# Attention's values product: two halves side by side as one stationary tile, their sum made in SBUF

## The chip, the cores and the metric

One Trainium2 chip (trn2), 8 cores. Each core runs the same program on its own 256 of the 2048 tokens, and the cores exchange nothing. The metric is the device time of the slowest core in microseconds.

## What is computed

One layer of a hybrid block on 2048 tokens of width 2048, all in float32. RMSNorm, one projection into q, k, v, two gates and a pooling input; sliding-window attention (16 query heads, 2 key and value heads, head size 64) beside a multi-scale pooling; both are gated by silu, projected, added to the input and normed again. The part at hand is the product of probabilities and values:

```python
p = jax.nn.softmax(jnp.concatenate([s_meta, s_band, sink_col], axis=-1), axis=-1)
p_meta = p[..., :N_META].astype(v.dtype)      # 16 meta tokens
p_band = p[..., N_META:-1].astype(v.dtype)    # 128 keys: the chunk before and the own chunk of 64
out_r = (jnp.einsum('bckgqm,bmkd->bcqkgd', p_meta, vm)
         + jnp.einsum('bckgqs,bcskd->bcqkgd', p_band, v_band))
...
mix = jnp.concatenate([a * jax.nn.silu(g_attn), p * jax.nn.silu(g_pool)], axis=-1)
```

## The kernel before

**Numbers in two parts.** TensorE multiplies in a reduced float32 format. So each operand is split: ScalarE copies the high part (`x_h`), VectorE subtracts it from the original (`x_l`), and a product is the sum of low times high, high times high and high times low (`parts`, L1065 to L1067). The weights go this way in 102 units of 128x1024 values: a DMA of SyncE's queue brings `raw`, ScalarE writes `wh` (L510), VectorE `wl` (L768), and TensorE uses both. Four slots hold split weights, so the splits run at most three units ahead of TensorE.

**Order.** Every engine walks through the same list of units n by a loop of its own and does the other work at numbers written out by hand, in the order of the statements in that loop. TensorE does it behind unit n (`between`). Units 20 to 35 are the gates of the attention, 36 to 52 the pooling inputs u with the pooling weights at 49, 53 to 69 the other gates with pooling weights at 59, and 70 to 101 the output projection.

**Attention** works on four windows c of 64 queries and two value heads v, eight groups (c, v), each with four pairs of heads. `scores(c)` comes at units 30, 36, 44 and 53. On VectorE `maxima(c)` (L911) follow one unit later, on ScalarE the exponentials (L632), on VectorE at +3 `sums(c)` with the reciprocal (L925), and on GpSimd the division `divide(c)` in two operations (L481), one per v. `probs(c, v)` (L1246 and L1248, at scores + 5 + 3v) transposes the probabilities on TensorE: 128 band keys to PSUM bank 5, 16 meta keys to bank 6. One unit later ScalarE copies `pm` and `p_h` and copies `pm` once more to another row (`probs_high`), and VectorE writes the low parts `pm` (L930) and `p_l` (L932, `probs_low`). `attend(c, v)` (at scores + 8 + 3v: units 38, 41, 44, 47, 52, 55, 61 and 64) multiplies by the values. When both v are done, `attended(c)` (L954) multiplies the result by half of the silu gate into `mixed`; the next window's first product waits for it.

**The product before.** A pair of heads shall come to rest in the upper and lower 64 of 128 PSUM partitions (a = 0, 1). The values lie in `v_h` and `v_l` with 64 zero columns on either side, so that a slice of 128 columns is [v, 0] or [0, v]. For each a there are three matmuls over the band and one over the meta rows (`vm`, with the parts stacked in 96 rows), each over the 256 columns of that half. All eight go into one half of bank 7. Eight matmuls make one group.

**Pooling, in the same stretch.** VectorE evacuates u (L873), GpSimd adds shifted copies (L472), VectorE makes `dif` (L889), ScalarE its high part and VectorE its low part. Gate tiles are evacuated by L877 and L880, then tanh on ScalarE (L653) and the silu steps on VectorE.

Of the kernel before, what the change touches and what calls it, by code (L numbers as in the profile page):

```python
# [17 lines left out]
F32 = mybir.dt.float32  # L18
# [8 lines left out]
P = 128  # L27
# [170 lines left out]
def build(nc, x_t, x_halo_t, x_own, weights, gain, sinks, pool_scale, fgain, rope_c, ident_c, mask_c, out):  # L198
    ctx = ExitStack()
    with ctx:  # L200
# [3 lines left out]
        def sem(name):  # L204
            return ctx.enter_context(nc.semaphore(name))
# [64 lines left out]
        VCOLS = (2 * KVH + 1) * DH  # L270
        v_h = sb("v_h", [P, WINDOWS, VCOLS], F32R)
        v_l = sb("v_l", [P, WINDOWS, VCOLS], F32R)
        vm = sb("vm", [96, VCOLS], F32R)
# [45 lines left out]
        p_tp, pm_hi, pt_hi, pt_lo, pv_done, pv_evac = (  # L319
            sem("p_tp"), sem("pm_hi"), sem("pt_hi"), sem("pt_lo"), sem("pv_done"), sem("pv_evac"))  # L320
# [37 lines left out]
        def v_blocks(ap):  # L358

            return ap[..., DH:VCOLS].rearrange("p w (v d) -> p w v d", v=KVH)[..., 0:DH]  # L360

        def pad_v(v, first):

            return v[:].rearrange("p (t c) d -> p t c d", c=2)[:, :, first, :]

        def meta_v(v, row):

            return v[row:row + META, DH:VCOLS].rearrange("p (v d) -> p v d", v=KVH)[:, :, 0:DH]
# [63 lines left out]
        def _(pool):  # L432
# [17 lines left out]
            for z in (v_h, v_l, vm, pm):  # L450
                nc.gpsimd.memset(z[:].bitcast(F32), 0.0).then_inc(zeroed, 1)
# [56 lines left out]
        def _(act):  # L508
# [85 lines left out]
            def values_high():  # L594
                act.wait_ge(zeroed, 7)
                act.wait_ge(v_moved, 2)
                v_tok = kv_tok[:, :, KVH * DH:KV_COLS]
                copy(v_blocks(pad_v(v_h, 0)), v_raw[:].rearrange("p t (v d) -> p t v d", v=KVH)).then_inc(v_hi, 1)
                copy(v_blocks(pad_v(v_h, 1)), v_tok[:, 1:1 + TILES, :].rearrange("p t (v d) -> p t v d", v=KVH)
                     ).then_inc(v_hi, 1)  # L600
                for r in (0, 32):
                    copy(meta_v(vm, r), heads(v_tok[0:META, 0, :], KVH)).then_inc(v_hi, 1)
# [43 lines left out]

            def gate_tanh(j):
                act.wait_ge(f_evac, FEATURE_NO["gate", j] + 1)
                if j >= 2:

                    act.wait_ge(g_silu, j - 1)
                src = mixed[:, j, :] if j < A_TILES else gate[:, j % 2, :]
                nc.scalar.activation(tanh[:, j % 2, :], src, ACT.Tanh, scale=0.5).then_inc(g_tanh, 1)  # L653

            def attention_high(t):

                act.wait_ge(s_done, WINDOWS)
                act.wait_ge(pv_evac, 2 * (t + 1))
                copy(mix_h[:, 0:PAIRS, ts(t, P)], mixed[:, 0:PAIRS, ts(t, P)]).then_inc(att_hi, 1)
# [25 lines left out]
            for n in range(UNITS):  # L685
# [36 lines left out]
                for c in range(WINDOWS):  # L722
                    if n == SCORES_AT[c] + 1:
                        exponentials(c)
                    for v in range(KVH):
                        if n == PROBS_AT[c, v] + 1:
                            probs_high(c, v)
# [29 lines left out]
        def _(dve):  # L757
# [84 lines left out]
            def values_low():  # L842
                dve.wait_ge(v_hi, 4)
                v_tok = kv_tok[:, :, KVH * DH:KV_COLS]
                tt(v_blocks(pad_v(v_l, 0)), v_raw[:].rearrange("p t (v d) -> p t v d", v=KVH),
                   v_blocks(pad_v(v_h, 0)).bitcast(F32), ALU.subtract)
                tt(v_blocks(pad_v(v_l, 1)), v_tok[:, 1:1 + TILES, :].rearrange("p t (v d) -> p t v d", v=KVH),
                   v_blocks(pad_v(v_h, 1)).bitcast(F32), ALU.subtract).then_inc(v_lo, 1)
                tt(meta_v(vm, 64), heads(v_tok[0:META, 0, :], KVH), meta_v(vm, 0).bitcast(F32), ALU.subtract
                   ).then_inc(v_lo, 1)  # L850
# [97 lines left out]

            def attended(c):

                dve.wait_ge(pv_done, KVH * (c + 1))
                dve.wait_ge(g_silu, A_TILES)
                m = mixed[:, 0:PAIRS, ts(c, CHUNK)]
                stt(m, heads(ps[:, 7, :], PAIRS), 0.5, m, ALU.mult, ALU.mult).then_inc(pv_evac, 1)  # L954
# [24 lines left out]
            for n in range(UNITS):  # L979
# [41 lines left out]
                for c in range(WINDOWS):  # L1021
                    if n == PV_AT[c]:
                        attended(c)
# [37 lines left out]
        def _(pe):  # L1061
# [189 lines left out]
            def attend(c, v):  # L1251
# [6 lines left out]
                if v == 0 and c > 0:  # L1258
                    pe.wait_ge(pv_evac, c)
                o = ps[:, 7, PPK * CHUNK * v:PPK * CHUNK * (v + 1)]  # L1260
                for a in range(2):
                    lo = 2 * DH * v + DH * (1 - a)
                    cols = slice(lo, lo + 2 * DH)

                    def half(p, rows=P):
                        return p[0:rows, :].rearrange("p (j a c) -> p j a c", a=2, c=CHUNK)[:, :, a, :]
                    parts(o, v_h[:, c, cols], v_l[:, c, cols], half(p_h), half(p_l), a == 0, False)
                    last = mm(o, vm[:, cols], half(pm, 96), start=False, stop=a == 1)
                last.then_inc(pv_done, 1)
# [156 lines left out]
```

## Time and profile before

| | |
|---|---|
| median of 2 runs | 340.15 us (339.88 to 340.41) |
| the profiled execution's own time | 339.64 us |
| its span, first to last instruction | 337.7 us (335.8 to 337.7 over the cores) |
| granted TensorE clock, mean | 0.990 to 0.995 of full speed |
| TensorE matmul busy | 324.0 us, 96% |
| VectorE busy | 236.6 us, 70% |
| ScalarE busy | 185.5 us, 55% |
| GpSimd busy | 61.3 us, 18% |

The page shows one execution on the slowest core. Line numbers are those of the kernel file, and L510 is a helper, the copy of ScalarE, which many steps use. In a timeline a line is: start, duration, engine, line, operation, output<-inputs with partitions x elements, count, and in brackets the idle time before it with what ended it. Matmuls are pipelined and their recorded durations overlap, so the distance of two starts says how long one holds the engine. Operations of VectorE and ScalarE also overlap their successor by about 0.1 us at the end.

### The profile page before, as it was taken

The numbers are of one execution on the slowest core, as the hardware profiler recorded it, in microseconds if no ns is written. First come the engines' busy times: TensorE is split into PE (matmuls) and PEld (weight loads), VectorE is DVE, ScalarE is ACT, GpSimd is POOL, SyncE is SP. The second block draws the span as 40 slices with busy tenths as digits, with TensorE's granted clock in tenths as the row PEclk, the third lists the DMA queues.
The fourth block names the chain that finished last, engine by engine and source line by source line (L and its number), as shares of the span: only waits on it lengthen the run. The fifth ranks groups of instructions, "written<-read, shape, count | busy, mean of one in ns | idle before, by whom it ended". The sixth has DMA issues, their size and how long they took to land.

```text
span 337.6 us, 5129 instructions; the slowest of 8 cores (335.8 to 337.7 us)
## 1 busy us (share of the span) xinstructions
PE 324.0 (96%) x1969; PEld 288.0 (85%) x1969; DVE 236.6 (70%) x333; ACT 185.5 (55%) x337; POOL 61.3 (18%) x59
## 2 busy tenths in 40 slices
PE   7999999999999999999999999999999999999980
PEld 4889888888888899999999989888888888888880
DVE  1777996659998794488695859988965555555611
ACT  3778974491935760926837375765544362355411
POOL 0000768500000020042184402000000030030300
PEclk9999999999999999999999999999999999999995
DMA  7999895034769573264443534658767857747055
GB/s 172 286 326 346 274 323 170 2 112 137 246 190 262 187 240 124 64 166 160 148 152 127 187 124 126 206 168 297 197 197 237 216 166 194 233 133 250 0 124 124
DMA packets 20056, 62.42 MB, mean 185 GB/s; under 512 B 2752, under 2 KB 3520, under 8 KB 19904
## 3 DMA queue, kind: packets, MB, share of 16 engines
q1 hardware_dynamic: 19888, 62.10, 60.4%
q8 instruction: 15, 0.25, 0.3%
q14 instruction: 9, 0.07, 0.1%
q10 hardware_dynamic: 144, 0.01, 0.0%
HBM read 60.00 MB, written 2.10 MB: 184 GB/s over the span
## 4 chain that ended last, share of the span: by engine, by line
PE 38%; DMA 12%; DVE 11%; ACT 6%; issue 6%; ACTq 0%; POOLq 0%; POOL 0%; DVEq 0%
PE ps L1146 14%; DMA raw<-in_weights 12%; PE ps L1147 7%; DVE wl L768 5%; PE ps L1065 4%; PE ps L1066 4%; PE ps L1067 4%; ACT xw_h L510 2%; ACT wh L510 2%; DVE xw_l L768 2%; PE ps L1235 1%; PE ps L1234 1%; PE ps L1248 1%; PE ps L1246 1%; ACT prob L632 1%
## 5 line engine op out<-in xcount | busy, mean ns | idle before, releaser
L768 DVE TENSOR_TENSOR wl<-raw,wh 128x1024 fp32r<-128x1024 f32 x71 | 93.2, 1320 | 44.1 <-ACT wh L510 43.8
L510 ACT ACTIVATE wh<-raw 128x1024 fp32r<-128x1024 f32 (+1 forms) x77 | 77.7, 1025 | 38.1 <-DMA raw<-in_weights 26.9
L1146 PE MATMUL ps<-act,wh 128*128 128x512 f32 x256 | 90.6, 397 | 0.3 <-DVE mixed L880 0.3
L1147 PE MATMUL ps<-act,wl 128*128 128x256 f32 x256 | 71.8, 280 | 0.0
L1146 PEld LDWEIGHTS ps<-act,wh 128*128 128x128 f32 x256 | 48.0, 188 | 11.5 <-issue 0.5
L1147 PEld LDWEIGHTS ps<-act,wl 128*128 128x128 f32 x256 | 48.4, 189 | 0.0
L1065 PE MATMUL ps<-act,wl 128*128 128x258 f32 (+3 forms) x128 | 36.7, 287 | 0.0
L1067 PE MATMUL ps<-act,wh 128*128 128x258 f32 (+3 forms) x128 | 36.2, 283 | 0.0
L1066 PE MATMUL ps<-act,wh 128*128 128x258 f32 (+3 forms) x128 | 36.2, 283 | 0.0
L768 DVE TENSOR_TENSOR xw_l<-raw,xw_h 128x1024 fp32r<-128x1024 f32 x16 | 19.6, 1226 | 17.6 <-ACT xw_h L510 17.5
L510 ACT ACTIVATE xw_h<-raw 128x1024 fp32r<-128x1024 f32 x16 | 17.0, 1060 | 20.6 <-DMA raw<-in_weights 20.6
L498 POOL TENSOR_TENSOR h<-h,fg 128x512 f32<-128x512 f32 x6 | 7.7, 1302 | 105.3 <-ACT h_squares L671 105.3
L1065 PE MATMUL ps<-xw_h,mix_l 128*128 128x512 f32 (+1 forms) x72 | 26.4, 367 | 0.2 <-DVE xw_l L768 0.2
L1066 PE MATMUL ps<-xw_h,mix_h 128*128 128x512 f32 (+1 forms) x72 | 26.3, 366 | 0.0
L1067 PE MATMUL ps<-wl,mix_h 128*128 128x512 f32 (+1 forms) x72 | 26.3, 366 | 0.0
L1066 PE MATMUL ps<-wh,mix_h 128*128 128x512 f32 (+1 forms) x72 | 26.3, 366 | 0.0
L1067 PE MATMUL ps<-xw_l,mix_h 128*128 128x512 f32 (+1 forms) x72 | 26.3, 365 | 0.0
L1065 PE MATMUL ps<-wh,mix_l 128*128 128x512 f32 (+1 forms) x72 | 26.3, 365 | 0.0
L481 POOL TENSOR_TENSOR prob<-prob,stat 128x576 f32<-128x576 f32 x8 | 11.5, 1454 | 74.8 <-DVE stat L925 74.8
L1065 PEld LDWEIGHTS ps<-act,wl 128*128 128x128 f32 x128 | 24.1, 188 | 0.1
L1066 PEld LDWEIGHTS ps<-act,wh 128*128 128x128 f32 x128 | 24.1, 188 | 0.0
L1067 PEld LDWEIGHTS ps<-act,wh 128*128 128x128 f32 x128 | 24.1, 188 | 0.0
(163 smaller groups left out, 651.6 us busy)
## 6 DMA issues: line engine op xcount, KB each, us to landing
raw<-in_weights SPq DMA_DIRECT2D x87, 512.0 KB, 4.4
h<-in_weights SPq DMA_DIRECT2D x11, 512.0 KB, 11.7
h<-in_x_own SPq DMA_DIRECT2D x4, 512.0 KB, 5.5
out<-h SPq DMA_DIRECT2D x8, 256.0 KB, 4.4
raw<-in_weights SPq DMA_DIRECT2D x6, 256.0 KB, 6.3
xt<-in_x_t SPq DMA_DIRECT2D x6, 256.0 KB, 15.0
halo_t<-in_x_halo_t SPq DMA_DIRECT2D x4, 256.0 KB, 14.1
fg<-in_fgain SPq DMA_DIRECT2D x1, 1024.0 KB, 5.9
```

The lines of the kernel that those rows point to most:

```text
L481: nc.gpsimd.tensor_tensor(prob[:, js, :], prob[:, js, :], stat[:, c % 2, 5, js].unsqueeze(2).broadcast_to([P, PPK, KEYS]), ALU.mult).then_ ...
L498: nc.gpsimd.tensor_tensor(h[:, t, ts(c, BANK)], h[:, t, ts(c, BANK)], fg[:, ts(c, BANK)], ALU.mult).then_inc(h_gain, 1)
L510: return nc.scalar.activation(dst, src, ACT.Copy, scale=scale)
L632: nc.scalar.activation(prob[:, j, :], ps[:, 2 + j // 3, KEYS * (j % 3):KEYS * (j % 3 + 1)], ACT.Exp, scale=DH ** -0.5, bias=st[:, 1, j:j + ...
L768: tt(split_slot(n, wl, xw_l), raw_buf(n), split_slot(n, wh, xw_h).bitcast(F32), ALU.subtract).then_inc(w_low, 1)
L1065: mm(out_ap, x_l, y_h, start=first, stop=False)
L1066: mm(out_ap, x_h, y_h, start=False, stop=False)
L1067: return mm(out_ap, x_h, y_l, start=False, stop=last)
L1146: mm(ps[:, bank, :], w_h, act[:, k, :, HALO:COLS], start=k == 0, stop=False)
L1147: return mm(ps[:, bank, 0:TOK], w_l, act_h[:, k, HALO:COLS], start=False, stop=k == KT - 1)
L1234: mm(o, q, kwin_h[:, c, j // PPK, :], start=True, stop=False)
L1235: last = mm(o, q, kwin_l[:, c, j // PPK, :], start=False, stop=True)
```

## The change

The zero padding goes. `vv` holds per window and value head three blocks of 64 columns: low part, high part, zeros. The stationary tile of the first matmul is [low, high] and is multiplied with all 512 columns of `p_h`; that of the second is [high, zeros], multiplied with `p_l`; the third is the meta tile [v, zeros] with `pm`. So all heads of the group land in one whole bank: partitions 0 to 63 hold high*p_l, low*p_h and the meta part, partitions 64 to 127 hold high*p_h. The two halves must be added. ScalarE copies the upper half to `att_h` in SBUF (`attended_high`), and VectorE adds the halves in two operations, one per a, of 64x256 elements into `att` (`attended_sum`). Both stand one unit behind `attend`, ScalarE's ahead of `probs_high` of the next group, VectorE's behind `probs_low` and `sums` of the same unit and ahead of `attended`. `attended(c)` now reads `att` in SBUF. As each group fills bank 7, every `attend` but the first waits for the sums of the group before it. GpSimd clears less: 512 columns of `vv`, 256 of `vm`, and `pm`.

```diff
@@ -267,10 +267,10 @@
         kwin_l = sb("kwin_l", [P, WINDOWS, KVH, KEYS], F32R)
-        VCOLS = (2 * KVH + 1) * DH
-        v_h = sb("v_h", [P, WINDOWS, VCOLS], F32R)
-        v_l = sb("v_l", [P, WINDOWS, VCOLS], F32R)
-        vm = sb("vm", [96, VCOLS], F32R)
+        vv = sb("vv", [P, WINDOWS, KVH, 3, DH], F32R)
+        vm = sb("vm", [96, KVH, 2, DH], F32R)
+        att_h = sb("att_h", [DH, PPK * P])
+        att = sb("att", [P, PAIRS, CHUNK])
         prob = sb("prob", [P, PAIRS, KEYS])
         p_h = sb("p_h", [P, PPK * P], F32R)
         p_l = sb("p_l", [P, PPK * P], F32R)
...
@@ -447,8 +448,8 @@
                     first = halo_t[:, 0:HALO_STEP, :] if i == 1 else halo_sum[:]
                     nc.gpsimd.tensor_tensor(halo_sum[:], first, halo_t[:, ts(i, HALO_STEP), :], ALU.add
                                             ).then_inc(x_sums, 1)
-            for z in (v_h, v_l, vm, pm):
-                nc.gpsimd.memset(z[:].bitcast(F32), 0.0).then_inc(zeroed, 1)
+            for z in (vv[:, :, :, 2, :], vm[:], pm[:]):
+                nc.gpsimd.memset(z.bitcast(F32), 0.0).then_inc(zeroed, 1)
             pool.wait_ge(zeroed, 1)
             pool.wait_ge(x_ms, 1)
...
@@ -644,6 +645,14 @@
                 act.wait_ge(pm_hi, 2 * n + 1)
                 copy(pm[64:64 + META, :], pm[0:META, :].bitcast(F32)).then_inc(pm_hi, 1)
+            def attended_high(c, v):
+                n = c * KVH + v
+                act.wait_ge(pv_done, n + 1)
+                if n > 0:
+
+                    act.wait_ge(pv_sum, 2 * n)
+                copy(att_h[:], ps[DH:P, 7, :]).then_inc(pv_moved, 1)
+
             def gate_tanh(j):
                 act.wait_ge(f_evac, FEATURE_NO["gate", j] + 1)
                 if j >= 2:
@@ -655,7 +664,7 @@
             def attention_high(t):
                 act.wait_ge(s_done, WINDOWS)
-                act.wait_ge(pv_evac, 2 * (t + 1))
+                act.wait_ge(pv_gated, 2 * (t + 1))
                 copy(mix_h[:, 0:PAIRS, ts(t, P)], mixed[:, 0:PAIRS, ts(t, P)]).then_inc(att_hi, 1)
             def pool_mix_high(j):
@@ -723,6 +732,9 @@
                     if n == SCORES_AT[c] + 1:
                         exponentials(c)
                     for v in range(KVH):
+                        if n == ATTEND_AT[c, v] + 1:
+                            attended_high(c, v)
+                    for v in range(KVH):
                         if n == PROBS_AT[c, v] + 1:
                             probs_high(c, v)
                 for j in range(GATES):
...
@@ -946,12 +957,23 @@
                 dve.wait_ge(mix_hi, j - A_TILES + 1)
                 tt(mix_l[:, j, :], mixed[:, j, :], mix_h[:, j, :].bitcast(F32), ALU.subtract).then_inc(mix_lo, 1)
+            def attended_sum(c, v):
+                n = c * KVH + v
+                dve.wait_ge(pv_done, n + 1)
+                dve.wait_ge(pv_moved, n + 1)
+                if v == 0 and c > 0:
+
+                    dve.wait_ge(pv_gated, c)
+                for a in range(2):
+                    tt(att[DH * a:DH * (a + 1), PPK * v:PPK * (v + 1), :], head_half(ps[0:DH, 7, :], a),
+                       head_half(att_h[:], a), ALU.add).then_inc(pv_sum, 1)
+
             def attended(c):
-                dve.wait_ge(pv_done, KVH * (c + 1))
+                dve.wait_ge(pv_sum, 2 * KVH * (c + 1))
                 dve.wait_ge(g_silu, A_TILES)
                 m = mixed[:, 0:PAIRS, ts(c, CHUNK)]
-                stt(m, heads(ps[:, 7, :], PAIRS), 0.5, m, ALU.mult, ALU.mult).then_inc(pv_evac, 1)
+                stt(m, att[:], 0.5, m, ALU.mult, ALU.mult).then_inc(pv_gated, 1)
             def attention_low(t):
                 dve.wait_ge(att_hi, t + 1)
@@ -1019,6 +1041,9 @@
                     if j >= A_TILES and n == GATE_END[j] + 4:
                         pool_mix_low(j)
                 for c in range(WINDOWS):
+                    for v in range(KVH):
+                        if n == ATTEND_AT[c, v] + 1:
+                            attended_sum(c, v)
                     if n == PV_AT[c]:
                         attended(c)
                 for t in range(TILES):
@@ -1255,18 +1280,12 @@
                 pe.wait_ge(pm_hi, 2 * n + 2)
                 if n == 0:
                     pe.wait_ge(v_lo, 2)
-                if v == 0 and c > 0:
-                    pe.wait_ge(pv_evac, c)
-                o = ps[:, 7, PPK * CHUNK * v:PPK * CHUNK * (v + 1)]
-                for a in range(2):
-                    lo = 2 * DH * v + DH * (1 - a)
-                    cols = slice(lo, lo + 2 * DH)
-
-                    def half(p, rows=P):
-                        return p[0:rows, :].rearrange("p (j a c) -> p j a c", a=2, c=CHUNK)[:, :, a, :]
-                    parts(o, v_h[:, c, cols], v_l[:, c, cols], half(p_h), half(p_l), a == 0, False)
-                    last = mm(o, vm[:, cols], half(pm, 96), start=False, stop=a == 1)
-                last.then_inc(pv_done, 1)
+                if n > 0:
+                    pe.wait_ge(pv_sum, 2 * n)
+                o = ps[:, 7, :]
+                mm(o, vv[:, c, v, 0:2, :].rearrange("p s d -> p (s d)"), p_h[:], start=True, stop=False)
+                mm(o, vv[:, c, v, 1:3, :].rearrange("p s d -> p (s d)"), p_l[:], start=False, stop=False)
+                mm(o, vm[:, v, :, :].rearrange("p s d -> p (s d)"), pm[:], start=False, stop=True).then_inc(pv_done, 1)
             def between(n):
```

## Rows read from the trace of the kernel before

**Rows 1.** Part 1 of the page, busy time of each engine.

```profile
PE 324.0 (96%) x1969; PEld 288.0 (85%) x1969; DVE 236.6 (70%) x333; ACT 185.5 (55%) x337; POOL 61.3 (18%) x59
```

**Rows 2.** Waits of TensorE in the whole span: line, releaser, us, times, longest.

```profile
PE ps L1091 <- ACT wh L510: 1.2, 1, 1.2
...
PE ps L1065 <- DVE mixed L954: 0.5, 1, 0.5
```

**Rows 3.** Timeline of TensorE around the first group: start us, us, line, operands.

```profile
133.90 0.28 PE L1065 MATMUL ps<-p_h,v_l 128*128 128x256 f32 x1
...
134.85 0.60 PE L1246 MATMUL ps<-ident,prob 128*128 128x128 f32 x4
```

**Rows 4.** Timeline of TensorE, consecutive gate matmuls of 512 and 256 columns.

```profile
225.23 0.40 PE L1146 MATMUL ps<-act,wh 128*128 128x512 f32 x1
225.47 0.28 PE L1147 MATMUL ps<-act,wl 128*128 128x256 f32 x1
```

**Rows 5.** Groups by line and form: the nearest rows to the added operations.

```profile
L510 ACT ACTIVATE p_h<-ps 128x512 fp32r<-128x512 f32 x8 | 4.6, 571 | 0.0
...
L873 DVE TENSOR_TENSOR u_buf<-ps,rstd_row 128x258 f32<-128x258 f32 x2 | 0.8, 396 | 0.0
```

**Rows 6.** Timeline of VectorE, then GpSimd, 143 to 149 us.

```profile
144.08 0.38 DVE L873 TENSOR_TENSOR u_buf<-ps,rstd_row 128x258 f32<-128x258 f32 x1
144.37 2.10 DVE L768 TENSOR_TENSOR wl<-raw,wh 128x1024 fp32r<-128x1024 f32 x1
146.39 1.37 DVE L889 SCALAR_TENSOR_TENSOR dif<-s_a,u_buf 128x256 f32<-128x256 f32 x1
...
144.24 3.23 POOL L481 TENSOR_TENSOR prob<-prob,stat 128x576 f32<-128x576 f32 x2 [11.44 <-DVE stat L925]
```

**Rows 7.** Timeline of VectorE and TensorE up to the one late group.

```profile
154.22 0.69 DVE L932 TENSOR_TENSOR p_l<-ps,p_h 128x512 fp32r<-128x512 f32 x1
154.82 0.68 DVE L954 SCALAR_TENSOR_TENSOR mixed<-ps,mixed 128x512 f32<-128x512 f32 x1
155.73 1.22 DVE L768 TENSOR_TENSOR wl<-raw,wh 128x1024 fp32r<-128x1024 f32 x1 [0.23 <-ACT wh L510]
...
155.65 0.35 PE L1065 MATMUL ps<-p_h,v_l 128*128 128x256 f32 x1 [0.54 <-DVE mixed L954]
```

**Rows 8.** Timeline of VectorE, 159 to 167 us.

```profile
159.51 1.49 DVE L911 TENSOR_REDUCE stat<-ps 128x3 f32<-128x432 f32 x3 [0.41 <-PE ps L1235]
...
166.21 1.23 DVE L768 TENSOR_TENSOR wl<-raw,wh 128x1024 fp32r<-128x1024 f32 x1 [1.52 <-ACT wh L510]
```

**Rows 9.** Timeline of VectorE and ScalarE, 172 to 182 us.

```profile
175.02 0.68 DVE L954 SCALAR_TENSOR_TENSOR mixed<-ps,mixed 128x512 f32<-128x512 f32 x1
...
179.01 0.42 DVE L889 SCALAR_TENSOR_TENSOR dif<-s_a,u_buf 128x256 f32<-128x256 f32 x1 [0.51 <-POOL s_a L472]
...
172.19 1.06 ACT L510 ACTIVATE wh<-raw 128x1024 fp32r<-128x1024 f32 x1 [2.07 <-PE ps L1067]
```

**Rows 10.** Timeline of VectorE, GpSimd and TensorE, 190 to 216 us.

```profile
192.66 1.48 DVE L911 TENSOR_REDUCE stat<-ps 128x3 f32<-128x432 f32 x3
...
203.72 0.20 DVE L925 RECIPROCAL stat<-stat 128x8 f32<-128x8 f32 x1
...
213.87 0.69 DVE L932 TENSOR_TENSOR p_l<-ps,p_h 128x512 fp32r<-128x512 f32 x1
...
204.00 2.50 POOL L481 TENSOR_TENSOR prob<-prob,stat 128x576 f32<-128x576 f32 x2 [10.57 <-DVE stat L925]
...
205.86 0.60 PE L1246 MATMUL ps<-ident,prob 128*128 128x128 f32 x4
...
215.25 0.28 PE L1065 MATMUL ps<-p_h,v_l 128*128 128x256 f32 x1
```

**Rows 11.** Timeline of GpSimd after the buffers are cleared.

```profile
64.52 1.71 POOL L455 TENSOR_TENSOR nrm<-nrm,half_c 128x3 f32<-128x3 f32 x1 [2.57 <-DVE nrm L784]
```

**Rows 12.** Busy time in stretches at the end; the 1.00 or 0.56 is the granted clock.

```profile
331.00:337.70 6.70, 0.00 (x0) 0.00 (x0) 1.15 (x2) 1.33 (x2) 0.00 (x0) 0.56 0.65 157
```

More of the change, by code:

```diff
@@ L318, in build @@
             sem("s_done"), sem("s_chain"), sem("max_ready"), sem("exp_done"), sem("r_ready"), sem("p_norm"))
-        p_tp, pm_hi, pt_hi, pt_lo, pv_done, pv_evac = (
-            sem("p_tp"), sem("pm_hi"), sem("pt_hi"), sem("pt_lo"), sem("pv_done"), sem("pv_evac"))
+        p_tp, pm_hi, pt_hi, pt_lo, pv_done, pv_moved, pv_sum, pv_gated = (
+            sem("p_tp"), sem("pm_hi"), sem("pt_hi"), sem("pt_lo"), sem("pv_done"), sem("pv_moved"), sem("pv_sum"),
+            sem("pv_gated"))
         g_tanh, g_silu, att_hi, att_lo, mix_f, mix_hi, mix_lo = (
@@ L356, in pool_tile_sums, with v_part, meta_v, head_half @@
             return sum(i // 2 + 1 for i in range(j + 1))
[L358 to L368, printed above, removed]
+        def v_part(first, part):
+            return vv[:].rearrange("p (t c) v s d -> p t c v s d", c=2)[:, :, first, :, part, :]
+        def meta_v(row):
+            return vm[row:row + META, :, 0, :]
+        def head_half(ap, i):
+            return ap.rearrange("p (j a c) -> p j a c", a=2, c=CHUNK)[:, :, i, :]
         def key_parts(kwin):
@@ L594, in values_high @@
             def values_high():
-                act.wait_ge(zeroed, 7)
+                act.wait_ge(zeroed, 6)
                 act.wait_ge(v_moved, 2)
                 v_tok = kv_tok[:, :, KVH * DH:KV_COLS]
-                copy(v_blocks(pad_v(v_h, 0)), v_raw[:].rearrange("p t (v d) -> p t v d", v=KVH)).then_inc(v_hi, 1)
-                copy(v_blocks(pad_v(v_h, 1)), v_tok[:, 1:1 + TILES, :].rearrange("p t (v d) -> p t v d", v=KVH)
+                copy(v_part(0, 1), v_raw[:].rearrange("p t (v d) -> p t v d", v=KVH)).then_inc(v_hi, 1)
+                copy(v_part(1, 1), v_tok[:, 1:1 + TILES, :].rearrange("p t (v d) -> p t v d", v=KVH)
                      ).then_inc(v_hi, 1)
                 for r in (0, 32):
-                    copy(meta_v(vm, r), heads(v_tok[0:META, 0, :], KVH)).then_inc(v_hi, 1)
+                    copy(meta_v(r), heads(v_tok[0:META, 0, :], KVH)).then_inc(v_hi, 1)
             def keys_high():
@@ L844, in values_low @@
                 v_tok = kv_tok[:, :, KVH * DH:KV_COLS]
[L845 to L850, printed above, removed]
+                tt(v_part(0, 0), v_raw[:].rearrange("p t (v d) -> p t v d", v=KVH), v_part(0, 1).bitcast(F32),
+                   ALU.subtract)
+                tt(v_part(1, 0), v_tok[:, 1:1 + TILES, :].rearrange("p t (v d) -> p t v d", v=KVH),
+                   v_part(1, 1).bitcast(F32), ALU.subtract).then_inc(v_lo, 1)
+                tt(meta_v(64), heads(v_tok[0:META, 0, :], KVH), meta_v(0).bitcast(F32), ALU.subtract).then_inc(v_lo, 1)
             def keys_low():
```

## The prediction

> **What bounds the kernel now.** The page's busy times come first: TensorE is busy for 324.0 of 337.6 us, VectorE for 70% and ScalarE for 55% of the span [rows 1]. That looks like a kernel that gains whatever is taken from TensorE. But the share is an average, so the waits of TensorE come next: in the whole middle of the kernel there is one, 0.5 us, of a values product for VectorE's gating of the window before it (L954) [rows 2]. One short wait says that the other engines are just in time there, not that they are far ahead. How far ahead is read from the timelines of VectorE and ScalarE between 134 and 216 us, the stage with the eight groups of the attention (four windows c, two value heads v).
>
> There the two engines hand work to each other without a pause that they could lose: ScalarE makes a high part, VectorE subtracts it, the next high part needs that. Only three of their idle spells are ended from outside: VectorE waits 0.41 us for the scores [rows 8], ScalarE 2.07 us for a free weight slot, and VectorE 0.51 us for GpSimd's window sums [rows 9]. I call this the vector chain. TensorE waits for it at three kinds of places: `attend` needs the low parts p_l, `probs` needs GpSimd's division, which starts right behind the reciprocal of L925, and weight units need `wl`. The margins before the change: the group (1, 0) is already late by the wait above [rows 7]. For `probs(3, 0)` GpSimd's first of two divisions ends at 204.00 + 1.25 = 205.25, and TensorE comes at 205.86, a margin of about 0.5. For `attend(3, 0)` p_l ends at 213.87 + 0.69 = 214.56, and TensorE comes at 215.25, a margin of 0.6 with some 0.1 for the signal [rows 10].
>
> **What is taken from TensorE.** A group was eight matmuls of 256 columns. From its first to the next work is 134.85 - 133.90 = 0.95 us, 0.12 each [rows 3]. In the gate products a 512-column matmul holds TensorE for 225.47 - 225.23 = 0.24 us [rows 4]. Its recorded 0.40 is a pipelined duration, so I take the distance of starts. Three of them are 0.71. Each group saves 0.24, and the eight save 1.9 us. That is the most that the change can bring, 0.6%.
>
> **What is added.** ScalarE gets a copy of 64x512 from PSUM per group. The nearest row is the copy of 128x512 into p_h, 0.571 [rows 5]. ScalarE starts the next operation about 0.1 before the recorded end, so I take 0.48, with 0.57 as the upper bound and 0.45 as the lower. VectorE gets two additions of 64x256 per group, one input in PSUM and one in SBUF. The nearest row is `u_buf`, 128x258 with the same kinds of inputs, 0.396 [rows 5]; the operation behind it starts 144.37 - 144.08 = 0.29 later [rows 6]. Bounds for the pair are 0.58 and 0.84, and I take 0.66. In all, 3.8 us go to ScalarE and 5.3 to VectorE. The gating multiply keeps its size, 0.68. Its first input moves from PSUM to SBUF, and that matters where GpSimd works: with both inputs in SBUF a `wl` takes 2.10 beside GpSimd's division [rows 6] and 1.22 without [rows 7], and `dif` takes 1.37 [rows 6] against 0.42 [rows 9], while `u_buf` with one input in PSUM keeps its 0.38 [rows 6]. The Trainium skill (SBUF — State Buffer, Who interferes with whom) has the rule for this: a VectorE instruction with two SBUF inputs is fully blocked by a GpSimd instruction that reads SBUF, one with a single SBUF input is not. The rows agree. By it the additions are never blocked, and the gating multiply now can be.
>
> The buffers cleared on GpSimd shrink. That is hidden: GpSimd is idle for 2.57 us before its next step, waiting for VectorE [rows 11]. The splits of the values keep their shapes. SyncE's queue is not changed; its loads follow the weight splits and come as much later as these, and the waits below are reached before a load is.
>
> **The vector chain with the additions.** I follow how much later it runs than before.
>
> It starts 0.24 earlier, because ScalarE's exponentials of window 1 wait for TensorE behind group (0, 0). The additions of (0, 0) come right behind the reciprocal, when GpSimd begins to divide. `wl` and `dif` behind them were blocked by GpSimd anyway (0.88 and 0.95 over their free times) [rows 6, 7, 9], so the additions fill time that was lost and cost nothing on the chain. They do hold `attend(0, 1)`: it needs p_l, made just ahead of the reciprocal, and now the additions behind it, 0.66 more. TensorE's first two savings, 0.5, are gone there.
>
> Copy (0, 1) stands ahead of the copies of group (1, 0) on ScalarE: +0.48. The chain is 0.24 late. TensorE is released in `attend(1, 0)` by the additions (0.66) in place of the gating (0.60): start 155.65 becomes about 155.95 [rows 7]. The gating then comes on top: 0.24 + 0.66 less the 0.23 that VectorE idled there, +0.6 [rows 7].
>
> Group (1, 0): only ScalarE's copy counts, since VectorE idled 1.52 for ScalarE there [rows 8] and its additions fit in. +0.48 makes +1.1.
>
> Group (1, 1): additions 0.66; the gating, now blocked by GpSimd's window sums, and the changed turns behind it, 0.7 (bounds: 0, and one gating more, 0.68, rounded up); less the 0.51 that VectorE idled for GpSimd [rows 9]. The chain is +2.0. ScalarE's wait of 2.07 swallows its copy.
>
> Group (2, 0): copy 0.48 and additions 0.66, both straight ahead of the maxima (L911) of window 3 and so of its exponentials and reciprocal: +3.1. GpSimd's first division ends at 205.25 + 3.1 = 208.35. TensorE starts `probs(3, 0)` at 208.5 in place of 205.86, 2.6 later [rows 10].
>
> Group (2, 1): additions 0.66 and 0.4 for a gating blocked by the second division make +4.1. p_l of (3, 0) ends at 214.56 + 4.1 = 218.7, and TensorE starts `attend(3, 0)` at 218.8 in place of 215.25, 3.55 later [rows 10].
>
> Behind that the margins are wide, and only the last two groups' savings are kept: 3.55 - 0.49 = +3.1 us at the end. The sum is 339.64 (the profiled execution's own time; 337.7 is its span) + 3.1 = 342.7. That execution lies 0.5 below the median of the runs, 340.15; on the median the change gives 343.2 us.
>
> The low bound takes the additions at 0.58 and the two blocked gatings at nothing, 0.7 + 0.4 less, and 0.08 less at four places: +1.7. The high one takes 0.84 at four places, 0.57 for the three copies, and 0.6 if the additions of (0, 0) are not hidden: 3.1 + 0.7 + 0.3 + 0.6 = +4.7.
>
> **Rivals.**
> *The saving is kept.* If the vector chain has slack that I read as work, TensorE stays the bound. For it speaks the 96% [rows 1] and that only one product waited [rows 2]. Against it are margins of half a microsecond. It loses the two first savings at most: 340.15 - 1.9 to - 1.4, 338.2 to 338.8. Chance 0.13.
> *Half and half.* The additions are partly absorbed, up to twice the margins; the end lies between 338.8 and 341.8. Chance 0.2.
> *Slower: the clock.* The new idle spells of TensorE, about 2.6 us at 205.9 and 0.7 some 10 us later, are longer than any that it had in its work: its longest wait was 1.2 [rows 2]. The only fallen clock of the trace stands at the end, 0.56 in a stretch in which TensorE does nothing for 6.7 us [rows 12]. The Trainium skill (TensorE: Matmul & The Clock Gate, What's actually happening) says that the slow state is the default and activity releases it; whether 2.6 us is enough idleness no row shows. If the clock fell to its lower level (1.2 for 2.4 GHz) behind that spell, each us of matmul work would cost one more: a unit is 24 matmuls of 0.12 [rows 3], so 3 to 6 us if it lasts for one or two units, 346 to 349. It decides from the first idle spell after which the granted clock falls. Chance 0.06.
> *My forecast*, 341.8 to 344.9, has 0.61.
>
> **How the numbers follow.** The range that is to hold 8 in 10 takes the forecast and most of the second rival: 339.4 to 345.0. A change of 2% is 6.8 us, about what a measurement of this kernel can tell from no change. The saving can't reach it (1.9 us), so faster gets 0.01. Slower needs 347, which only the upper part of the clock rival reaches: 0.03. The rest, 0.96, is within 2%, and inside it I expect slightly slower, by about 0.9%.
>
> **What would show it.** In the profile of the changed kernel: three matmuls of 512 columns per group, starts 0.24 apart; ScalarE's new copy near 0.57 and VectorE's additions near 0.4 each; `attend(0, 1)` waiting for the additions (0, 0); a wait of about 0.8 before `attend(1, 0)`; a wait of 2 to 3 us at `probs(3, 0)` for GpSimd and a smaller one at `attend(3, 0)` for VectorE. TensorE's busy time is down by up to 2 us and its waits are up by some 5. I am wrong if those two late waits are missing, or if the additions take much less than 0.29 each.

## The result, and the profile after

The changed kernel takes 1.0205 times as long as the one before (95% interval 1.0177 to 1.0232): about 7 us more, where the prediction had 3. Its median is 347.1 us, against 340.15, and the profiled execution 346.1. Its cores span 340.0 to 344.3 us; before they lay within 335.8 to 337.7. In some executions the cores of a die ran at a lower mean clock and took longer; all ratios, medians and profiles here leave those out.

Part 1 of the page after. Beside [rows 1] TensorE's busy time has hardly changed, and its share has fallen from 96 to 94%: the busy time doesn't tell what happened.

```profile
PE 324.6 (94%) x1929; PEld 284.6 (83%) x1929; DVE 241.6 (70%) x349; ACT 191.6 (56%) x345; POOL 58.6 (17%) x58
```

The waits of TensorE after, on the slowest core (us in total, times, longest). Before there was one in this stage [rows 2]:

```profile
PE ps L1090 <- DVE xw_l L780: 2.1, 2, 1.8
PE ps L1271 <- POOL prob L482: 2.1, 1, 2.1
PE ps L1286 <- DVE att L968: 1.7, 2, 1.1
...
PE ps L1090 <- DVE wl L780: 0.9, 1, 0.9
...
PE ps L1286 <- DVE p_l L943: 0.4, 1, 0.4
```

The timeline of TensorE after, at the first group and at four later places. A group is three matmuls, 0.23 apart, and takes 133.99 - 133.29 = 0.70 us (0.95 in [rows 3]). The saving is there. Then come the waits:

```profile
133.29 0.39 PE L1286 MATMUL ps<-p_h,vv 128*128 128x512 f32 x1
133.52 0.39 PE L1287 MATMUL ps<-p_l,vv 128*128 128x512 f32 x1
133.75 0.40 PE L1288 MATMUL ps<-pm,vm 96*128 96x512 f32 x1
133.99 0.60 PE L1271 MATMUL ps<-ident,prob 128*128 128x128 f32 x4
...
144.20 0.47 PE L1286 MATMUL ps<-p_h,vv 128*128 128x512 f32 x1 [0.58 <-DVE att L968]
...
155.76 0.47 PE L1286 MATMUL ps<-p_h,vv 128*128 128x512 f32 x1 [1.10 <-DVE att L968]
...
208.96 0.66 PE L1271 MATMUL ps<-ident,prob 128*128 128x128 f32 x4 [2.09 <-POOL prob L482]
...
219.25 0.50 PE L1286 MATMUL ps<-p_h,vv 128*128 128x512 f32 x1 [0.35 <-DVE p_l L943]
```

Core by core the starts differ by an offset from the beginning of the kernel, so I count from the first values product. `attend(1, 0)` came after 155.65 - 133.90 = 21.75 us before [rows 3, 7] and after 155.76 - 133.29 = 22.47 now, `probs(3, 0)` after 71.96 and now 75.67, `attend(3, 0)` after 81.35 and now 85.96 [rows 3, 10]. TensorE loses 0.7, then 3.7, then 4.6 us.

**Two stages.** A is from the first values product to the first matmul of the output projection, B from there to the last matmul. The rows of before, then of after; the last line of each is ScalarE's split of the last weight unit:

```profile
240.44 0.39 PE L1065 MATMUL ps<-wh,mix_l 128*128 128x512 f32 x1
...
328.78 0.28 PE L1067 MATMUL ps<-xw_l,mix_h 128*128 128x256 f32 x1
...
313.50 1.06 ACT L510 ACTIVATE xw_h<-raw 128x1024 fp32r<-128x1024 f32 x1 [1.91 <-DMA raw<-in_weights]
```

```profile
244.79 0.50 PE L1090 MATMUL ps<-wh,mix_l 128*128 128x512 f32 x1
...
322.31 0.50 PE L1090 MATMUL ps<-xw_h,mix_l 128*128 128x512 f32 x1 [1.82 <-DVE xw_l L780]
...
335.20 0.28 PE L1092 MATMUL ps<-xw_l,mix_h 128*128 128x256 f32 x1
...
319.94 1.06 ACT L511 ACTIVATE xw_h<-raw 128x1024 fp32r<-128x1024 f32 x1 [2.63 <-DMA raw<-in_weights]
```

Before, A = 240.44 - 133.90 = 106.54 and B = 328.78 - 240.44 = 88.34. After, A = 244.79 - 133.29 = 111.50 and B = 335.20 - 244.79 = 90.41. All eight cores, from the same rows of each:

| | A, us | B, us, by core |
|---|---|---|
| before | 106.5 to 106.6 | 88.3 87.6 87.6 87.6 87.6 87.6 88.1 87.6 |
| after | 110.9 to 111.5 | 88.6 88.7 88.8 89.5 89.9 87.7 89.4 90.4 |

So the loss has two parts: 4.3 to 5.0 us in the attention's stage, on every core, and up to 2.8 us in the output projection, on some. The prediction had the first, at 3.1, and not the second. With the first alone the time would be 340.15 + 4.3 to 5.0, an estimate of 344.4 to 345.2; the second brings it to 347.

### The profile page after: what moved, and what is told of

It reads as the page before. It is cut to its first block, busy times and chain, and to the rows that moved or that the text cites. A ratio compares the mean times of both kernels' runs of the same rounds, so it can differ in the third digit from the quotient of the medians.

```text
span 344.3 us, 5087 instructions; the slowest of 8 cores (340.0 to 344.3 us)
## 1 busy us (share of the span) xinstructions
PE 324.6 (94%) x1929; PEld 284.6 (83%) x1929; DVE 241.6 (70%) x349; ACT 191.6 (56%) x345; POOL 58.6 (17%) x58
## 4 chain that ended last, share of the span: by engine, by line
DVE 21%; PE 15%; ACT 13%; DMA 13%; issue 11%; ACTq 0%; POOLq 0%; POOL 0%; DVEq 0%
DMA raw<-in_weights 13%; DVE wl L780 9%; PE ps L1171 7%; ACT wh L511 5%; PE ps L1172 3%; ACT prob L633 2%; ACT xw_h L511 2%; DVE xw_l L780 2%; ACT pm L511 1%; DVE att L968 1%; DVE dif L900 1%; DVE gate L888 1%; PE ps L1090 1%; PE ps L1092 1%; PE ps L1091 1%
## 5 line engine op out<-in xcount | busy, mean ns | idle before, releaser
L780 DVE TENSOR_TENSOR wl<-raw,wh 128x1024 fp32r<-128x1024 f32 x71 | 91.7, 1297 | 45.5 <-ACT wh L511 45.4
L1172 PE MATMUL ps<-act,wl 128*128 128x256 f32 x256 | 71.5, 279 | 0.0
```

Of the source, the lines that this page charges most:

```text
L780: tt(split_slot(n, wl, xw_l), raw_buf(n), split_slot(n, wh, xw_h).bitcast(F32), ALU.subtract).then_inc(w_low, 1)
L1172: return mm(ps[:, bank, 0:TOK], w_l, act_h[:, k, HALO:COLS], start=False, stop=k == KT - 1)
```

## The experiments

**The matmuls alone, and the additions alone.** First the calls of `attended_high` and `attended_sum` are taken out and the gating reads PSUM again:

```diff
-                        if n == ATTEND_AT[c, v] + 1:
-                            attended_high(c, v)
...
-                        if n == ATTEND_AT[c, v] + 1:
-                            attended_sum(c, v)
...
-                if n > 0:
-                    pe.wait_ge(pv_sum, 2 * n)
+                if v == 0 and c > 0:
+                    pe.wait_ge(pv_gated, c)
```

> The changed kernel without ScalarE's copy and VectorE's additions: only the three matmuls of 512 columns per group are left. The two halves are not added and each window's second group overwrites its first, so that part of the attention is left out. Gating reads PSUM as in the kernel before. Measured by stages: A is from the first values product to the first matmul of the output projection (106.55 us before on every core, 110.9 to 111.5 after), B is from there to the last matmul (87.6 us before on six cores, up to 90.4 after). Theory (the additions cost, the matmuls save): A is 106.55 - 1.7 = 104.9, B 87.6 to 88, the time 0.995 of before, about 339.2. Rival (the new matmul form itself, or its 512-column output bank, costs): A stays at 106.5 or above and the time is not below before.

Measured: ratio 0.9966 (0.9936 to 0.9996), A = 105.0 to 105.3. TensorE's saving is real and worth 0.3% where nothing is paid for it. The waits of TensorE on the slowest core:

```profile
PE ps L1084 <- DVE xw_l L777: 1.2, 1, 1.2
...
PE ps L1265 <- POOL prob L482: 0.7, 2, 0.4
PE ps L1280 <- DVE mixed L973: 0.5, 1, 0.5
```

B was 87.6 on four cores and up to 89.4 on the others, which the expectation did not have. I come back to it below.

Then the additions stay and the products go back to eight matmuls of 256 columns:

```diff
-                mm(o, vv[:, c, v, 0:2, :].rearrange("p s d -> p (s d)"), p_h[:], start=True, stop=False)
...
+                for a in range(2):
+                    mm(oa, lo_hi, half(p_h), start=True, stop=False)
+                    mm(oa, hi_0, half(p_h), start=False, stop=False)
+                    mm(oa, hi_0, half(p_l), start=False, stop=False)
+                    last = mm(oa, vm[:, v, :, :].rearrange("p s d -> p (s d)"), half(pm, 96), start=False, stop=True)
```

> The changed kernel with its copies and additions, but with eight matmuls of 256 columns per group as before (0.95 us per group instead of 0.71; one product per half is added twice, so the numbers are not those of the attention). Theory: the chain through ScalarE and VectorE sets the pace, so TensorE's longer groups cost only where they start the chain and behind its last late point: A = 110.9 + 0.24 + 0.5 = 111.6, the whole time 0.5 to 1 above the changed kernel. Rival (TensorE's saving is fully in the changed kernel's time): A rises by 8 x 0.24 = 1.9 to 112.8.

Measured: A = 111.3 to 112.0, ratio 1.0167 (1.0098 to 1.0236). A is 0.5 above the changed kernel in the mean of the eight cores (111.7 against 111.2); the whole saving would have been 1.9. So in the changed kernel about three quarters of TensorE's saving are lost in waits. The whole time can't show this 0.5, since B differs more from one execution to the next.

**Which of the two additions.** First ScalarE's copy is left out, and VectorE adds a buffer of zeros:

```diff
-                        if n == ATTEND_AT[c, v] + 1:
-                            attended_high(c, v)
...
-                dve.wait_ge(pv_moved, n + 1)
```

> The changed kernel without ScalarE's copies: VectorE adds a buffer of zeros in SBUF to the lower half, so the upper half is left out of the attention. Stages as before: A from the first values product to the first matmul of the output projection, B from there to the last matmul. Theory: three of the eight copies (0.62 each) lie on the path to the reciprocal of window 3; A falls from 110.9 by 1.4 to 1.9, to 109.0 to 109.5. Rival (only the additions count): A stays within 0.4 of 110.9.

Then VectorE's additions are left out, and the gating waits for the copies and reads PSUM:

```diff
-                    for v in range(KVH):
-                        if n == ATTEND_AT[c, v] + 1:
-                            attended_sum(c, v)
...
-                if n > 0:
-                    pe.wait_ge(pv_sum, 2 * n)
+                if n > 0:
+                    pe.wait_ge(pv_moved, n)
+                if v == 0 and c > 0:
+                    pe.wait_ge(pv_gated, c)
```

> The changed kernel with ScalarE's copies but without VectorE's additions; the gating reads the bank in PSUM as before, so the halves are not added and each window's second group overwrites its first. Theory: the additions on the path (0.88 a pair at (0, 1), (1, 1), (2, 0), (2, 1)) and the blocked gating go, the copies stay: lateness of 0.7 to 1.1 at probs(3, 0), A = 107.0 to 107.6. Rival (the copies are the larger part): A above 108.5.

Measured: without the copies A = 108.3 to 108.9 on seven cores (109.7 on one), without the additions 107.6 to 108.3 on seven (108.7 on one). Against 111.2, the mean with both, the means are 108.6 and 107.9: the copies are worth 2.6 us, more than I expected, and the additions 3.3 (with them goes the gating's input in SBUF, as the gating reads PSUM again). A with neither is 105.2 (products alone), 6.0 below; 2.6 and 3.3 make 5.9. They add up, as pieces of one chain would.

**Off the chain.** Two things are moved, the second on VectorE, right behind `maxima(3)`:

```diff
                         if n == PROBS_AT[c, v] + 1:
                             probs_high(c, v)
+                for c in range(WINDOWS):
+                    for v in range(KVH):
+                        if n == ATTEND_AT[c, v] + 1:
+                            attended_high(c, v)
...
+                if n == ATTEND_AT[2, 0] + 2:
+                    attended_sum(2, 0)
```

> The changed kernel with two things moved, nothing left out: ScalarE's copy stands behind the copies of the next group's probabilities and not ahead of them, and the additions of group (2, 0) stand behind the maxima of window 3 and not ahead. Theory: three copies (0.62 each) and one pair of additions (0.88) leave the path to the reciprocal of window 3, 2.7 us; its lateness of 3.7 against before falls to 1.0 to 1.5, the wait at probs(3, 0) from 2.1 to 0 or 0.5, A from 110.9 to 108.2 or 108.9, the time to 343.5 to 345. Rival (the copy was hidden, the additions bind wherever they stand): A stays at 110 or above.

Measured: A = 109.3 to 110.4, the profiled execution 342.6 us and another one 342.8. The waits of TensorE, slowest core:

```profile
PE ps L1289 <- DVE att L969: 2.0, 3, 1.1
PE ps L1093 <- DVE wl L781: 1.3, 1, 1.3
...
PE ps L1274 <- POOL prob L482: 0.5, 1, 0.5
```

The wait for GpSimd at `probs(3, 0)` fell from 2.1 to 0.5 as expected. But the products now wait for the additions in three places (2.0 in all), since these wait for a later copy. Of 2.7 expected 1.5 came (means of A, 111.2 and 109.7). The rival, that the place doesn't matter, had A at 110 or above; six of the eight cores are below. The time is some 4 us under the changed kernel's, more than A gives: B is over 87.8 on two cores only, up to 88.8.

**Only late.** Nothing of the change; VectorE loses time once, at unit 58:

```diff
                 dve.wait_ge(w_high, n + 1)
+                for r in range(4 if n == 58 else 0):
+                    nc.vector.tensor_reduce(spare[:, r:r + 1], raw_buf(n), AX_X, ALU.add)
                 tt(split_slot(n, wl, xw_l), raw_buf(n), split_slot(n, wh, xw_h).bitcast(F32), ALU.subtract
```

> The kernel before with nothing of the change: VectorE gets four useless reductions of 128x1024 (about 1.2 us each, 4.6 to 4.9 in all) ahead of the weight split of unit 58. That makes VectorE late by about as much as the change does at that place, once. Theory (late weight splits hold back the weight loads, and the output projection, in which loads arrive at about the pace of TensorE, can't make up for it): A is 106.55 + 4.1 = 110.7, and B grows on some cores from 87.6 to as much as 89 or 90, so that the slowest core is 5 to 7 us late. Rival (B grew in the changed kernel for another reason than lateness, or by chance): B stays at 87.6 to 88.1 on all cores and the time is 4 us above before.

Measured: A = 110.3 to 110.5 on five cores and 111.8 to 111.9 on three, B = 87.6 to 87.7 on seven cores and 88.9 on one, ratio 1.0105 (1.0081 to 1.0130). The wait for GpSimd at `probs(3, 0)` is that of the changed kernel, with one for `wl` before it. On the three cores with the longer A the granted clock fell to 0.50 for 3.4 us behind this wait (more under the rivals, below). The slowest core:

```profile
PE ps L1249 <- POOL prob L482: 2.2, 1, 2.2
...
PE ps L1149 <- DVE wl L771: 1.1, 1, 1.1
PE ps L1068 <- DVE mixed L957: 0.5, 1, 0.5
```

So lateness of VectorE of this size at this place does cost A some 3.9 us, and 1.4 more where the clock falls. But B did not grow, though the whole kernel was 4 us late. That speaks for the rival as I wrote it, and with the first experiment (not late, B up to 89.4) it refutes my first idea of B, that being late lengthens it.

**What B hangs on.** On nearly every core of every trace B is, within 0.3, 87.6 plus what the split of the last weight unit is later than 72.3 us after the stage's start. (The largest exception is core 7 of the second execution of the changed kernel: 91.5 by this sum, 92.9 measured. There the granted clock fell to 0.50 for 3.4 us inside the stage, behind a wait of 1.98.) In the rows above: before 313.50 - 240.44 = 73.1 and B 88.3, after 319.94 - 244.79 = 75.2 and B 90.4, with TensorE waiting 1.82 us for it. What differs at the start of the stage is how far ahead of TensorE the loads are. Counted back from the last of ScalarE's splits, unit 70, the stage's first, is split this long before TensorE uses it, with B beside it:

| | unit 70 ahead, us | cores with B over 87.8 | largest B |
|---|---|---|---|
| before, two executions | 5.7 to 7.2 | 3 of 16 | 88.7 |
| only late (at unit 58) | 5.9 to 7.9 | 1 of 8 | 88.9 |
| products alone | 5.2 to 6.0 | 4 of 8 | 89.4 |
| additions alone; off the chain; no copy; no additions | 4.6 to 5.4 | 15 of 32 | 90.6 |
| after, three executions | 4.6 to 5.1 | 18 of 24 | 92.9 |

Core by core, with 5.7 us and more 5 of 27 are late, with less 36 of 61; a short lead makes slow cores likely, it doesn't fix them. The clearest exception is "off the chain": 4.6 to 4.8 us on all eight cores, as in the changed kernel, and two late. The loads themselves show the lost lead too: that of unit 76 is issued 4.4 to 6.3 us after the stage's start before, 6.6 to 7.9 in the changed kernel. The rows come from three or more chips, so I compare within one as well: before again 1 of 8, no copy and no additions 10 of 16; only late 1 of 8, products alone 4 of 8, additions alone and off the chain 5 of 16. In "only late" VectorE had caught up by unit 70. In the changed kernel it had not; that groups (3, 0) and (3, 1) go on adding to its lateness up to there is my reading. With the products alone nothing is added; there TensorE reaches the stage 1.4 us earlier, and the lead is shorter by about as much. Three runs look at this. First the second look at both kernels:

> The kernel before once more, unchanged, for a second look at B on eight cores. Theory: A 106.55 on all cores; the first unit of the output projection is split 5.7 to 7.2 us ahead, and B is 87.6 on most cores and at most 88.5. Rival (B is only chance and has nothing to do with the change): B reaches 89 to 90 here too.

> The changed kernel once more, unchanged, for a second look at its output projection. Theory: A 110.8 to 111.6, the first unit of the stage split 4.6 to 4.9 us ahead, B above 87.8 on at least half of the cores, mean near 89. Rival (B's growth was chance of one execution): B as before, 87.6 on most cores.

> The changed kernel a third time, for the same question: B above 87.8 on at least half of the cores by the theory, at 87.6 on most by the rival.

Before again: A 106.5 to 106.6, B 87.6 on seven cores and 88.7 on one, 339.8 us. After again: A 110.8 to 111.6, B over 87.8 on six cores, up to 92.9 (about 1.5 of it the fallen clock); the third time on five cores, up to 92.6; both 349.0 us. So the growth comes back in every execution of the changed kernel that was traced, its size varies by core and execution, and the slowest core sets the time. The waits of the third execution's core 0, with B = 92.6:

```profile
PE ps L1090 <- DVE xw_l L780: 3.8, 2, 2.0
...
PE ps L1271 <- POOL prob L482: 2.2, 1, 2.2
```

Then the loads of the stage are made fewer, in the changed kernel:

```diff
-    sp.dma_start(fg[:], fgain.broadcast_to([P, D])).then_inc(fg_in, 16)
+    sp.dma_start(fg[:, 0:BANK], fgain[:, 0:BANK].broadcast_to([P, BANK])).then_inc(fg_in, 16)
```

> The changed kernel, but the load of the final gain at the start of the output projection brings a quarter of it (0.25 MB in place of 1 MB) and that quarter scales all four output blocks, so the output's gain is wrong in three of them. In this and the other traces B is 87.6 plus the time by which the split of the last weight unit starts later than 72.3 us after the stage's start: 75.1 and 90.4 on the changed kernel's slowest core, 73.1 and 88.3 on core 0 of before. Theory (the stage is short of DMA time, and the change starts it with weight loads less far ahead: the first unit split 4.6 us ahead against 5.7 to 7.2 before): 0.75 MB less at some 200 GB/s are 3 to 4 us of DMA time, so the last split starts at 70 to 72, B is 87.6 to 87.8 on all cores, A unchanged at 110.9 to 111.5, slowest span 341 to 342 in place of 344.3. Rival (B grows by something else than the DMA's load): B still reaches 89 to 90 on some cores.

Measured: B = 87.6 to 87.7 on six cores and 88.7 and 88.8 on two, A 110.8 to 112.4, slowest span 343.0. B came down on most cores and not on all, with the last split at 71.5 to 73.5. That fits the load on the DMA being a part of it, but one execution doesn't show it: "off the chain" has two late cores and 88.8 as well, with the whole gain load. The whole time (344.7) fell less than expected, because A was longer on the slowest core.

And last the lead alone is taken away, in the kernel before:

```diff
                 dve.wait_ge(w_high, n + 1)
+                for r in range(3 if n == 68 else 0):
+                    nc.vector.tensor_reduce(spare[:, r:r + 1], raw_buf(n), AX_X, ALU.add)
                 tt(split_slot(n, wl, xw_l), raw_buf(n), split_slot(n, wh, xw_h).bitcast(F32), ALU.subtract
```

> The kernel before with nothing of the change: three useless reductions of 128x1024 on VectorE (some 3.5 us) ahead of the weight split of unit 68, so near the start of the output projection. TensorE should not wait for it (its margin there is some 5 us), but the splits and with them the weight loads come later against TensorE. Theory (the lost lead of the loads alone lengthens the output projection): A stays at 106.5 to 107.0, the first unit of the stage is split 4 to 5 us ahead in place of 5.7 to 7.2, and B is above 88 on several cores with a slowest of 89 to 90, so the time is 1 to 2.5 us above before. Rival (B needs the whole lateness of the changed kernel, or is chance of one execution): B stays at 87.6 with one or two cores up to 88.7, as in the two executions of before, and the time is within 0.5 of before.

Measured: unit 70 is split 4.6 us ahead, B is over 87.8 on six cores, 88.2 to 90.3, and A 107.3 to 107.8 on seven (108.7 on one). Ratio 1.0078 (1.0050 to 1.0105). A is 0.8 longer than before, not unchanged as the theory had it: TensorE waits 0.4 for the evacuation of a gate tile, a margin that I had not looked at. Core 0:

```profile
PE ps L1068 <- DVE xw_l L771: 1.4, 1, 1.4
...
PE ps L1068 <- DVE mixed L957: 0.5, 1, 0.5
PE ps L1149 <- DVE gate L883: 0.4, 1, 0.4
```

Before on the same chip takes 2.7 us less, and A explains 0.8 to 1.2 of it. So a kernel with none of the change gets a longer output projection as soon as VectorE is late at its start: the lost lead is enough. Its mean B is 88.9, that of the changed kernel on the same chip 89.4 and 89.5, and the largest 90.3 against 92.6 and 92.9, so whether the lead is the whole of it stays open.

## Why the prediction was wrong

**Right.** The bound was read rightly: not TensorE, in spite of its 96%, but the chain through ScalarE and VectorE with margins of half a microsecond. Products alone and additions alone show it from both sides. The saving per group (0.24) is as measured. So are the places of the waits: `attend(0, 1)`, `attend(1, 0)`, `probs(3, 0)` for GpSimd, `attend(3, 0)` for p_l. The direction was forecast too.

**Hidden additions, right.** The additions of (0, 0) stand behind the reciprocal, and `wl` behind them took 1.22 where it had taken 2.10 [rows 6]. VectorE's timeline after:

```profile
143.23 0.83 DVE L968 TENSOR_TENSOR att<-ps,att_h 64x256 f32<-64x256 f32 x2
144.09 0.43 DVE L884 TENSOR_TENSOR u_buf<-ps,rstd_row 128x258 f32<-128x258 f32 x1
144.43 1.22 DVE L780 TENSOR_TENSOR wl<-raw,wh 128x1024 fp32r<-128x1024 f32 x1
145.56 1.37 DVE L900 SCALAR_TENSOR_TENSOR dif<-s_a,u_buf 128x256 f32<-128x256 f32 x1
...
154.75 0.86 DVE L968 TENSOR_TENSOR att<-ps,att_h 64x256 f32<-64x256 f32 x2
155.65 0.69 DVE L976 SCALAR_TENSOR_TENSOR mixed<-att,mixed 128x512 f32<-128x512 f32 x1
156.25 1.22 DVE L780 TENSOR_TENSOR wl<-raw,wh 128x1024 fp32r<-128x1024 f32 x1
```

`dif` starts 145.56 - 133.29 = 12.27 after the first product; before it was 12.49 [rows 3, 6]. That is about the predicted -0.24. This agrees with the rule of the Trainium skill (SBUF — State Buffer, Who interferes with whom): the additions, with one input in SBUF, went on beside the division, and the `dif` with two was held for 1.37. The `wl` between them has two inputs in SBUF as well and took its free 1.22, although GpSimd divided from 143.39 on: two such inputs can be held, and are not always.

**Mis-sized: the additions.** The step took 0.66 for a pair. The pair takes 155.65 - 154.75 = 0.90 in the rows above, and 0.86 at (0, 0): beyond the upper bound of 0.84. I had taken from `u_buf` that the next operation starts 0.1 before the recorded end. Four pairs on the chain make 0.24 more each, 1.0 in all.

**Mis-sized: the copy.** The step took 0.48. ScalarE's rows before and after:

```profile
152.59 0.42 ACT L510 ACTIVATE dif_h<-dif 128x256 fp32r<-128x256 f32 x1 [2.49 <-DVE dif L889]
152.92 0.57 ACT L510 ACTIVATE pm<-ps 16x512 fp32r<-16x512 f32 x1
```

```profile
151.77 0.42 ACT L511 ACTIVATE dif_h<-dif 128x256 fp32r<-128x256 f32 x1 [2.48 <-DVE dif L900]
152.21 0.59 ACT L511 ACTIVATE att_h<-ps 64x512 f32<-64x512 f32 x1
152.83 0.59 ACT L511 ACTIVATE pm<-ps 16x512 fp32r<-16x512 f32 x1
```

From `dif_h` to `pm` it was 0.33 and is now 152.83 - 151.77 = 1.06: the copy costs 0.73 on the chain, its 0.59 and an overlap with each neighbour that is gone. Three copies make 0.25 more each, 2.2 in all. Without the copies A fell by 2.6, for what I had put at 1.4; 0.4 of that has no row.

**Mis-sized the other way: the blocked gatings.** They were put at 0.7 and 0.4. But no gating was blocked: the four took 0.69, 0.69, 0.74 and 0.69 with both inputs in SBUF, against 0.68 [rows 9]. The start of p_l of (3, 0) was put 4.1 later. On core 0, where the first product starts at 133.08 now, it starts at 218.27, so (218.27 - 133.08) - (213.87 - 133.90) = 5.2 later [rows 3, 10]. With the copies and additions as measured the sum would be 4.1 + 1.75 = 5.85, so 0.6 of the 1.1 did not come. (A slip in the sum changes nothing: 0.24 + 0.66 - 0.23 is 0.67, not 0.6, and the later totals agree with 0.67.)

Sum: `probs(3, 0)` was put 2.6 later and came 3.7 later, `attend(3, 0)` 3.55 and 4.6. With 4.6 less the last two groups' 0.5, A would have grown by 4.1. It grew by 4.3 on cores 0, 2 and 5, where TensorE also waits 0.2 for gate tiles near the end. On cores 1, 3 and 7 these waits are 0.3 to 0.6, and on cores 4 and 6 the clock fell; they make the rest, up to 5.0.

**The step that failed** is "Behind that the margins are wide, and only the last two groups' savings are kept". For TensorE's products that holds: `attend(3, 1)` waits for nothing. For the weight loads it doesn't. The raw buffers are freed by VectorE's splits, and a load can't be issued before. The prediction named this ("its loads follow the weight splits and come as much later as these") and priced it at nothing, because the waits of TensorE come first. But the output projection has loads at nearly the pace of its products. Three raw buffers take turns, and the stage has 32 weight units in 87.6 us, so a buffer has 3 x 2.74 = 8.2 us for one round. A load lands 4.8 us after its issue in the median, and the splits take 1.06 and 1.22:

```profile
raw<-in_weights SPq DMA_DIRECT2D x28, 512.0 KB, 4.8
```

These make 7.1 us, an estimate without the signals between them; a load that is 1 us slow uses up what is left. The rate is not shown to be the limit: the stage asks for 17.8 MB in 87.6 us, 203 GB/s, and the DMA moved 321 earlier in the kernel before (the last number):

```profile
42.00:51.00 9.00, 9.00 (x56) 8.04 (x55) 6.84 (x10) 5.51 (x9) 3.51 (x2) 1.00 0.97 321
```

With so little room, lead that is lost at the stage's start is slow to come back, and it is the lead that bridges slow loads. Against the slowest core of before (88.3 and 88.7) B costs 2 to 4 us.

**The rivals.** The saving kept, and half and half: refuted. The clock rival was right on some cores. On core 7, the slowest of the profiled execution, TensorE stood still for 2.5 us of this stretch, and the granted clock (the 1.00) stayed at its higher level of 2.4 GHz:

```profile
205.00:220.00 15.00, 12.49 (x78) 10.56 (x78) 13.24 (x22) 8.97 (x15) 2.50 (x2) 1.00 0.49 151
```

On core 6 of the same execution it fell to the lower level, 1.2 GHz, where the wait for GpSimd ended. The stretch, then TensorE's timeline on core 6, and for comparison the last row on core 7:

```profile
209.10:212.40 3.30, 3.30 (x16) 3.00 (x17) 3.20 (x7) 0.92 (x3) 1.16 (x1) 0.50 0.32 124
```

```profile
209.03 1.11 PE L1271 MATMUL ps<-ident,prob 128*128 128x128 f32 x4 [2.10 <-POOL prob L482]
...
211.22 0.41 PE L1092 MATMUL ps<-dif_l,wh 128*128 128x256 f32 x1
211.43 0.41 PE L1090 MATMUL ps<-dif_h,wl 128*128 128x256 f32 x1
...
214.39 0.40 PE L1171 MATMUL ps<-act,wh 128*128 128x512 f32 x1
```

```profile
212.99 0.50 PE L1171 MATMUL ps<-act,wh 128*128 128x512 f32 x1
```

A matmul of 256 columns now holds TensorE for 0.21 in place of 0.12. The gate product comes 214.39 - 209.03 = 5.36 us after the wait, on core 7 212.99 - 208.96 = 4.03. The low level lasts 3.4 us and takes 1.7 us of full clock. Of that 0.4 and 0.7 reach A on cores 4 and 6, since TensorE waits less behind it. In the three executions of the changed kernel this happened on 10 of 24 cores, behind waits of 2.1 to 2.2, while the other 14 had the same wait and no fall. In "only late" it was 3 of 8 cores, where 1.4 us reached A, and on the 16 cores of before none. So the rival had its mechanism and its place right, on part of the cores, and its price of 3 to 6 us too high. That the measured 347 lies in its range is chance: the slowest core of the profiled execution had no fall.

**Open.** Why single cores get slow loads in one execution and not in the next was not tried. Nor whether a longer ring of raw buffers would keep the lead, nor why "off the chain", with the changed kernel's short lead, has so few late cores, nor what decides on which cores the clock falls. No version beats the kernel before by more than the 0.3% of the products alone, and that one doesn't add the halves.

## What to carry to other kernels

Work that moves from the engine with 96% to engines with 70% and 55% is paid at the margin of the chain that joins them, and an added small operation costs there its recorded duration and the overlap with its neighbours, not less. When a stage lives from loads at nearly its own pace, look at how far ahead the loads are at its start, not only at whether its products wait: lateness of whatever frees the load buffers can be paid at the end of the stage. Look at every core, too: the slowest one kept its clock while others lost it. And a saving of 0.6% is gone with a few new waits of this kind.

## What was new about the hardware

An addition of 64x256 (0.41 recorded, 0.44 apart) costs VectorE what one of 128x258 costs (0.396 [rows 5]), and a copy of 64x512 from PSUM costs ScalarE 0.596, against 0.571 for 128x512 [rows 5]: half the partitions save nothing. The output projection of the changed kernel took from 87.6 to 92.9 us on the cores of its three executions, where that of the kernel before took 87.6 on 13 of 16: the same instructions, with some 2 us less of lead for the loads. And in an otherwise dense stretch a single wait of 2.1 to 2.2 us was followed by 3.4 us at half the granted clock on 10 of 24 cores, and by none on the others.
